# A hybrid attention and state-space layer on eight cores: states by two x tiles from high and low parts, latents split later, C tiles in fp32

## The chip, the cores and the metric

One Trainium2 chip, eight cores. Every core computes 128 of the 1024 output rows and does alone what it needs for them; no core waits for another. The metric is the device time of the slowest core in microseconds. Names used below: TensorE (PE in the rows, PEld its weight loads), VectorE (DVE), ScalarE (ACT), GpSimd (POOL), SyncE (SP, which issues most loads).

## The reference, cut to what matters

```python
u = x * (1 + scale) + shift              # scale, shift, gate from c @ w_ada + b_ada
q_lat, kv_lat, z_attn, xbc, dt_raw, z_ssm = split(u @ w_in)
xbc = silu(causal_depthwise_conv(xbc))   # 4 taps; x (1024), B (2*128), C (2*128)
# attention: latents rms-normed, q and k, v from them, rope, causal softmax
kv = (rms_norm(c_kv) @ w_kvb)
# state space, chunks of 128 tokens
states = einsum('bclgn,bclgr,bclgrp->bcgrpn', B, decay_to_end, x * dt)
y = y_diag + C @ previous_states * exp(a_cum) + x * d_skip
mixed = concat([o_attn * silu(z_attn), rms_norm(y * silu(z_ssm))]) @ w_out
out = layer_norm(ALPHA * x + gate * mixed)
```

All inputs and the output are float32; sequence 1024, model width 1024, 8 attention heads over a latent of 256, 16 state-space heads of 64 in two groups of state size 128.

## The kernel before, in words

**Precision.** Most products are taken in fp32r with each operand split into a high part (a rounding copy on ScalarE) and a low part (the value minus the high part). The helper `three` (lines 486 to 489) adds high times high, high times low and low times high: three matmuls in place of one. A few products are plain fp32: the states, `ssm_inside`, `absorb` and all transposes.

**Weight blocks.** Weights of 128 x 512 stream through a list of blocks: 8 of the first stage, 62 of the middle (`MID`), 3 of the query (`QB0`), the rest of the output projection (`WO0` on). Each goes through three places: a raw slot (3 of `raw`, 2 of `spare` in the middle, 4 of `more` at the end), loaded by SyncE (`weights`, line 375); a high part, copied by ScalarE (`high`, 918); a low part, subtracted by GpSimd (`low`, 466). High and low parts have 5 slots (`NSPLIT`); a block's slot is free when TensorE has used the block five before. A raw slot is free when its block's low part is done. Five low parts of the output projection are VectorE's. All queues run strictly in the order written.

**The middle stage.** `MID` holds 4 C blocks, then Z blocks (0.7 us of TensorE each, gates and query latent), and between them pairs of X blocks for the x tiles 2 to 7 (24 matmuls a block). `gaps` (line 676) says which smaller jobs TensorE does ahead of which block; `before` and `after` (1102 on) do the same for ScalarE. `AT_X[j, a]` is the place of half a of x tile j.

**First part.** VectorE makes the modulation and low parts of u; tiles of B and of x 0 and 1 are projected first, then the latents of eight chunks (`wkvh`, line 556 on). VectorE meanwhile runs, in this order (lines 1406 to 1423): the convolutions 0 to 3, each copy of a chunk's latents (`kv_copy`), B's tokens from their transposes (`b_tokens`), the rope angles, `c_conv_of` for the two C tiles, the last latent copy, the time steps, an inverse root, and then (1528 on) the weighted tokens of the x tiles, the scaling of the latents (1532), the masked product of C and B, segments and convolutions. `project_c` (543) makes the two C tiles behind chunks 5 and 6 with 24 matmuls of 132 columns each, from the split blocks, into banks 6 and 7.

**States.** For x tile j, `turn_x(j)` transposes 8 chunks, VectorE's `weighted(j)` (1463) writes the 7 earlier chunks, times decay and step, into `xw[:, j % 2]`, and `states(j)` (646) multiplies them with B's tokens: 7 fp32 matmuls of 128 columns into a quarter of bank 7. `keep_state` (1053) copies the result. X blocks of tile t wait for the tokens of tile t-2 (709) and for ScalarE's `own_x`.

**Latents.** ScalarE copies all scaled latents in one instruction to `ckh` (`latent_keys_high`, ahead of X tile 3); GpSimd takes the low parts `ckl` in four pieces between the weight blocks. They are used only in `values` (824). VectorE's `gate_part(0)` and SyncE's load of the mask wait for them too, as mask and `gacc` take the latents' place.

**Into the tail.** Behind the last X block TensorE does `states(6)`, the last query blocks, transposes, `turn_keys(3)`, `absorb(0)`, `turn_x(7)`, `ssm_inside(0)`, `absorb(1)`, `states(7)`, `ssm_inside(1)`, `absorb(2)` and `(3)`, and then scores, exponentials, transposed probabilities, values and output blocks, two heads at a time. ScalarE takes the table of the exponential, the high parts of output blocks 1 to 4, and then the first exponential (1180 to 1205). VectorE's order there: row maximum 0, the y additions, row maximum 1, the inverse root of y, then `turned_low(0)` and row maximum 2 (1615 to 1681). `scores(h)` waits for the maximum of head h-2, so the scores of head 4 for the third.

Of the kernel before, what the change touches and what calls it, by code (L numbers as in the profile page):

```python
# [16 lines left out]
F32 = mybir.dt.float32  # L17
# [69 lines left out]
NRAW, NSPLIT = 3, 5  # L87

# [10 lines left out]
def build_program(nc):  # L99
# [24 lines left out]
    with ctx:  # L124
# [64 lines left out]
        (mask, gacc), e2 = at(where["kvs"], [("mask", [P, S], F32), ("gacc", [P, D], F32)])  # L189
        assert e2 <= where["kr"]  # L190
        (qth, qtl), _ = at(where["kr"], [("qth", [P, 3, P], F32R), ("qtl", [P, 3, P], F32R)])
        (xo,), _ = at(where["kr"], [("xo", [P, D], F32)])
# [10 lines left out]

        (gd_h,), _ = at(where["gd"], [("gd_h", [P, SSM_H, P], F32R)])
# [25 lines left out]
        def both(i):  # L230
# [21 lines left out]
            "proj_evac", "conv_start", "conv_done", "silu_done"))  # L252
        c_evac, c_conv, c_silu, b_kept = sem("c_evac"), sem("c_conv"), sem("c_silu"), sem("b_kept")
# [85 lines left out]

        def split_to(b):  # L340

            q = b % NSPLIT
            return wh[:, q, 0:width(b)], wl[:, q, 0:width(b)]

        def split_done(eng, b):
# [3 lines left out]
            elif b in VECTOR_LOWS:  # L349
                eng.wait_ge(w_split_v, VECTOR_LOWS.index(b) + 1)  # L350
            else:
                eng.wait_ge(w_split, b + 1 - MID0 - sum(v < b for v in VECTOR_LOWS))
# [21 lines left out]
        def _(sp):  # L374
            def weights(b):
                if raw_before[b] is not None:
# [47 lines left out]
            sp.wait_ge(ck_split, 4)  # L424
# [4 lines left out]
            sp.wait_ge(st_ready, CH)  # L429
# [10 lines left out]
            sp.wait_ge(w_used, used(WO0 - 1))  # L440
# [10 lines left out]
        def _(pool):  # L451
# [14 lines left out]
            def low(b):  # L466
                hi, lo = split_to(b)
                pool.wait_ge(w_hi, b + 1)
                pool.tensor_tensor(lo, raw_of(b), hi.bitcast(F32), ALU.subtract).then_inc(w_split, 1)  # L469

            keys_at = {AT_X[j, 1] + 1: j - 3 for j in range(3, 7)}
            for m in range(len(MID)):
                low(MID0 + m)
                if m in keys_at:

                    r = keys_at[m]
                    pool.wait_ge(ck_hi, 1)
                    c = slice(2 * r, 2 * r + 2)
                    pool.tensor_tensor(ckl[:, c, :], kvs[:, c, 0:KVLAT], ckh[:, c, :].bitcast(F32), ALU.subtract).then_inc(ck_split, 1)
            for b in range(QB0, NBLK):  # L480
# [4 lines left out]
        def _(pe):  # L485
# [57 lines left out]
            def project_c(m):  # L543

                _, t, a = MID[m]
                h, l = split_to(MID0 + m)
                split_done(pe, MID0 + m)
                if a == 0:

                    pe.wait_ge(conv_done, 4)  # L550
                for i in range(4):
                    mm = three(bk(6 + t - XC0)[:, 0:P + TAPS], h[:, i * P:(i + 1) * P], l[:, i * P:(i + 1) * P],
# [1254 lines left out]
```

## Time and profile before

| | us |
|---|---|
| median of 3 runs | 330.59 (330.13 to 330.79) |
| the profiled execution, its own time | 331.19 |
| its span, first to last instruction, slowest core | 329.4 |
| spans of the eight cores | 328.5 to 329.4 |
| granted TensorE clock, mean of each core | 0.991 to 0.993 |

The span is what the trace shows; 1.8 us lie around it. A row of a timeline gives start and duration in us from the span's start, the engine, the line of the program, the operation, what it writes and reads, the shape, how many instructions are merged (x3), and in brackets the idle time ahead of it and what ended it. TensorE's durations overlap, so its work is read from starts. An fp32 matmul shows as two instructions.

### The profile page before, as it was taken

To read this page: it belongs to the slowest core of one execution; us is meant where nothing else is said; L and a number is where in the kernel's file an instruction comes from. 1 tells how busy PE (TensorE), PEld (TensorE's weight loads), DVE (VectorE), ACT (ScalarE), POOL (GpSimd) and SP (SyncE) were. 2 spreads that over 40 slices of the span, in tenths; PEclk is the share of its full clock that TensorE was granted. 3 is DMA by queue.
4 is the path that set the end of the run, shared out by engine and by line. 5 is a ranking of instruction groups with operands and counts; after the bars stand their busy time and mean duration, and the time that the engine had idled before them with its cause. 6 is when DMAs were issued, how large, how long until landed. Compare 5 with 4: busy or idle time off the path is not lost.

```text
span 329.4 us, 4722 instructions; the slowest of 8 cores (328.5 to 329.4 us)
## 1 busy us (share of the span) xinstructions
PE 316.6 (96%) x1766; PEld 274.1 (83%) x1766; DVE 222.1 (67%) x353; ACT 159.1 (48%) x275; POOL 130.7 (40%) x107
## 2 busy tenths in 40 slices
PE   8999899999999999999999999999999999999990
PEld 5877688989998888888888888889788989898970
DVE  0788887999776999672525533687795454363966
ACT  3233333954245475333587444473555372665740
POOL 1000000332054785666776565721510260739610
PEclk9999999999999999999999999999999999999997
DMA  7999998042043553354535455446499291568401
GB/s 141 325 319 320 328 314 303 13 126 59 0 103 79 174 109 120 99 159 120 142 93 117 139 122 133 101 155 237 99 245 307 71 260 31 164 187 223 130 0 64
DMA packets 21944, 51.32 MB, mean 156 GB/s; under 512 B 2465, under 2 KB 3873, under 8 KB 21666
## 3 DMA queue, kind: packets, MB, share of 16 engines
q1 hardware_dynamic: 20194, 44.91, 47.9%
q10 hardware_dynamic: 1728, 6.12, 6.4%
q8 instruction: 14, 0.23, 0.3%
q14 instruction: 8, 0.07, 0.1%
HBM read 50.50 MB, written 0.52 MB: 155 GB/s over the span
## 4 chain that ended last, share of the span: by engine, by line
PE 73%; DMA 13%; DVE 8%; SPq 2%; ACT 2%; issue 1%; DVEq 0%; ACTq 0%
PE banks L487 19%; PE banks L489 18%; PE banks L488 18%; DMA kv_raw<-w_kv 5%; DMA wada<-w_ada_rows 5%; DVE cx L1375 4%; PE banks L656 3%; DMA xin<-xt 3%; PE banks L641 2%; PE banks L821 2%; PE banks L762 1%; PE banks L740 1%; PE banks L798 1%; PE banks L797 1%; PE banks L843 1%; DVE wada L1284 1%
## 5 line engine op out<-in xcount | busy, mean ns | idle before, releaser
L469 POOL TENSOR_TENSOR wl<-raw,wh 128x512 fp32r<-128x512 f32 (+1 forms) x53 | 72.9, 1393 | 155.5 <-ACT wh L923 155.5
L923 ACT ACTIVATE wh<-raw 128x512 fp32r<-128x512 f32 (+1 forms) x63 | 37.0, 617 | 54.6 <-PE banks L489 29.9
L469 POOL TENSOR_TENSOR wl<-spare,wh 128x512 fp32r<-128x512 f32 (+1 forms) x26 | 34.1, 1324 | 29.3 <-ACT wh L923 29.3
L487 PE MATMUL banks<-uh,wh 128*128 128x512 f32 (+1 forms) x112 | 42.6, 380 | 0.0
L489 PE MATMUL banks<-uh,wl 128*128 128x512 f32 (+1 forms) x112 | 41.9, 374 | 0.0
L488 PE MATMUL banks<-ul,wh 128*128 128x512 f32 (+1 forms) x112 | 41.9, 374 | 0.0
L1375 DVE SCALAR_TENSOR_TENSOR cx<-banks,colv_sb,cx 128x1023 f32<-128x1023 f32 (+2 forms) x21 | 26.9, 1282 | 0.7
L1284 DVE CUSTOM_DVE_ANT_0 wada<-wada,crow,colv_sb 128x1024 f32<-128x1024 f32 x16 | 19.9, 1282 | 9.4 <-DMA wada<-w_ada_rows 9.4
L923 ACT ACTIVATE wh<-spare 128x512 fp32r<-128x512 f32 (+1 forms) x26 | 15.7, 619 | 19.8 <-PE banks L489 19.7
L528 PE MATMUL banks<-ul,wh 128*128 128x512 f32 x64 | 25.0, 391 | 0.0
L529 PE MATMUL banks<-uh,wl 128*128 128x512 f32 x64 | 24.9, 389 | 0.0
L489 PEld LDWEIGHTS banks<-uh,wl 128*128 128x128 f32 x112 | 21.1, 188 | 3.8
L488 PEld LDWEIGHTS banks<-ul,wh 128*128 128x128 f32 x112 | 21.1, 189 | 3.4
L487 PEld LDWEIGHTS banks<-uh,wh 128*128 128x128 f32 x112 | 21.1, 188 | 3.4
L487 PE MATMUL banks<-wkvh,uh 128*128 128x336 f32 x64 | 20.7, 323 | 0.3 <-DVE kvs L1382 0.3
L489 PE MATMUL banks<-wkvh,ul 128*128 128x336 f32 x64 | 20.3, 317 | 0.0
L488 PE MATMUL banks<-wkvl,uh 128*128 128x336 f32 x64 | 20.3, 316 | 0.0
L469 POOL TENSOR_TENSOR wl<-more,wh 128x512 fp32r<-128x512 f32 x13 | 17.7, 1383 | 3.5 <-ACT wh L923 3.5
L487 PE MATMUL banks<-pth,ckh 128*128 128x256 f32 x64 | 18.2, 284 | 0.0
L489 PE MATMUL banks<-pth,ckl 128*128 128x256 f32 x64 | 18.1, 283 | 0.0
L488 PE MATMUL banks<-ptl,ckh 128*128 128x256 f32 x64 | 18.1, 283 | 0.0
L1371 DVE TENSOR_TENSOR banks<-banks,colv_sb 128x21 f32<-128x21 f32 x9 | 1.6, 183 | 23.1 <-ACT cx L977 23.1
(259 smaller groups left out, 785.8 us busy)
## 6 DMA issues: line engine op xcount, KB each, us to landing
wada<-w_ada_rows SPq DMA_DIRECT2D x7, 1024.0 KB, 15.0
raw<-w_z SPq DMA_DIRECT2D x18, 256.0 KB, 3.5
raw<-w_out SPq DMA_DIRECT2D x16, 256.0 KB, 4.7
more<-w_out SPq DMA_DIRECT2D x16, 256.0 KB, 4.4
wgate<-w_gate ACTq DMA_DIRECT2D x8, 512.0 KB, 5.8
xin<-xt SPq DMA_DIRECT2D x7, 512.0 KB, 15.7
spare<-w_z SPq DMA_DIRECT2D x14, 256.0 KB, 3.0
raw<-w_xbc SPq DMA_DIRECT2D x9, 256.0 KB, 3.6
```

Of the source, the lines that this page charges most:

```text
L469: pool.tensor_tensor(lo, raw_of(b), hi.bitcast(F32), ALU.subtract).then_inc(w_split, 1)
L487: pe.matmul(dst, ah, bh, start=start, stop=False)
L488: pe.matmul(dst, ah, bl, start=False, stop=False)
L489: return pe.matmul(dst, al, bh, start=False, stop=stop)
L528: pe.matmul(bk(2 * t + n), h[:, t * P:(t + 1) * P], ul[:, k, c], start=False, stop=False)
L529: mm = pe.matmul(bk(2 * t + n), l[:, t * P:(t + 1) * P], uh[:, k, c], start=False, stop=k == KT - 1)
L641: mm = pe.transpose(bk(x_bank(j) + c // 4)[:, (c % 4) * P:(c % 4 + 1) * P], conv_tile(2 + j)[:, c * P:(c + 1) * P], ident[:])
L656: mm = pe.matmul(bk(7)[:, (j % 4) * P:(j % 4 + 1) * P], btok[:, c, g * P:(g + 1) * P], xw[:, j % 2, c, :], start=c == 0, stop=c == PRIOR - 1)
L821: mm = pe.transpose(bk(4 + q)[:, t * P:(t + 1) * P], sc[:, h % 2, kt * P:(kt + 1) * P], ident[:])
L923: act.activation(split_to(b)[0], raw_of(b), ACT.Copy).then_inc(w_hi, 1)
L1284: ins = dve.tensor_tensor_reduce(a, a, crow[:], 1.0, colv[:, col + k:col + k + 1], ALU.mult, ALU.add, accum_out=modc[:, 8 * part + k:8 * p ...
L1375: ins = dve.scalar_tensor_tensor(o, src[:, k:k + S] if i == 0 else src[:, 0:S - back], tap(k), o, ALU.mult, ALU.add)
```

## The change

**C tiles.** Each C tile is made by 8 fp32 matmuls from the raw weight slots and `u_own`, the own 132 tokens as the sum of u's high and low parts, which GpSimd makes in two instructions. Both tiles follow chunk 4, in banks 2 and 3. The four C blocks have no high and low parts any more, so the slots' numbering skips them (`split_turn`), and the loads that reuse their raw slots wait for TensorE instead (`DIRECT`).

**States.** B's tokens of the 7 chunks get high and low parts (`btok_h` on ScalarE behind `silu(2)`, `btok_l` on GpSimd), and so do the weighted tokens of each x tile (`tokens_high` on ScalarE, `tokens_low` on GpSimd; the last low part on VectorE). `states(i)` takes x tiles 2i and 2i+1 at once: 21 matmuls of 256 columns. They stand ahead of `AT_X[3,1]`, `AT_X[5,0]`, `AT_X[7,0]`, and behind `ssm_inside(1)`.

**Latents.** `latent_keys_high` moves behind `absorbed_high(3)`, its low parts behind the low part of output block 0. The parts of the tokens stand where `ckh` and `ckl` will be. Mask and `xo` swap places: the mask's load no longer waits for the low latents, `xo`'s does.

```diff
+DIRECT = range(MID0, MID0 + NC)
...
+        (u_own,), e2 = at(where["ckh"], [("u_own", [P, KT, P + TAPS], F32)])
+        (xw_h, btok_h), e2 = at(where["ckh"], [("xw_h", [P, 2, PRIOR, P], F32R), ("btok_h", [P, PRIOR, 2 * P], F32R)])
+        (xw_l,), _ = at(where["xw"], [("xw_l", [P, 2, PRIOR, P], F32R)])
+        (btok_l,), _ = at(where["btok"], [("btok_l", [P, PRIOR, 2 * P], F32R)])
...
+        def split_turn(b):
+            return b if b < MID0 else b - NC
...
             def weights(b):
+                if raw_before[b] in DIRECT:
+                    sp.wait_ge(w_used, used(raw_before[b]))
...
-            sp.wait_ge(ck_split, 4)
             sp.dma_start(mask[:], mask_in).then_inc(mask_in_s, 16)
...
-            sp.wait_ge(w_used, used(WO0 - 1))
+            sp.wait_ge(ck_split, 4)
             sp.dma_start(xo[:], xo_in).then_inc(xo_in_s, 16)
...
+            def tokens_of_b_low(g):
+                pool.wait_ge(bt_hi, g + 1)
+                c = slice(g * P, (g + 1) * P)
+                pool.tensor_tensor(btok_l[:, :, c], btok[:, 0:PRIOR, c], btok_h[:, :, c].bitcast(F32), ALU.subtract).then_inc(bt_split, 1)
+            def tokens_low(j):
+                pool.wait_ge(xw_hi, j + 1)
+                pool.tensor_tensor(xw_l[:, j % 2], xw[:, j % 2], xw_h[:, j % 2].bitcast(F32), ALU.subtract).then_inc(xw_split, 1)
+            tokens_at = {AT_X[3, 0] + 3: 0, AT_X[3, 0] + 5: 1}
+            tokens_at.update({AT_X[j + 1, 1] + NSPLIT: j for j in range(2, 7)})
+            pool.wait_ge(u_split, KT)
+            for q in range(2):
+                ks = slice(4 * q, 4 * q + 4)
+                pool.tensor_tensor(u_own[:, ks, :], uh[:, ks, S - P - TAPS:S].bitcast(F32), ul[:, ks, S - P - TAPS:S].bitcast(F32),
+                                   ALU.add).then_inc(own_ready, 1)
+            for m in range(NC, WO0 - MID0):
+                if m in tokens_at:
+                    tokens_low(tokens_at[m])
                 low(MID0 + m)
+                if m == NC:
+                    tokens_of_b_low(0)
+                    tokens_of_b_low(1)
+            low(WO0)
+            pool.wait_ge(ck_hi, 1)
+            for r in range(4):
+                c = slice(2 * r, 2 * r + 2)
+                pool.tensor_tensor(ckl[:, c, :], kvs[:, c, 0:KVLAT], ckh[:, c, :].bitcast(F32), ALU.subtract).then_inc(ck_split, 1)
...
+            def project_c(g):
+                if g == 0:
+                    pe.wait_ge(btr_evac, 2)
+                for a in range(2):
+                    b = MID0 + 2 * g + a
+                    pe.wait_ge(own_ready, a + 1)
+                    pe.wait_ge(w_in[raw_slot[b]], 16 * raw_turn[b])
+                    w = raw_of(b)
+                    for i in range(4):
+                        mm = pe.matmul(bk(2 + g)[:, 0:P + TAPS], w[:, i * P:(i + 1) * P], u_own[:, 4 * a + i, :],
+                                       start=a == 0 and i == 0, stop=a == 1 and i == 3)
+                    mm.then_inc(w_used, 1)
...
+            def states(i):
+                if i < 3:
+                    pe.wait_ge(xw_split, 2 * i + 2)
+                else:
+                    pe.wait_ge(xw_split, 2 * i + 1)
+                    pe.wait_ge(xw_last, 1)
...
                 for c in range(PRIOR):
+                    mm = three(dst, btok_h[:, c, g], btok_l[:, c, g], xw_h[:, :, c, :], xw_l[:, :, c, :], c == 0, c == PRIOR - 1)
...
             silu(2)
+            for g in range(2):
+                c = slice(g * P, (g + 1) * P)
+                act.wait_ge(btr_evac, 2 * g + 2)
+                act.activation(btok_h[:, :, c], btok[:, 0:PRIOR, c], ACT.Copy).then_inc(bt_hi, 1)
             act.wait_ge(ang_ready, 1)
...
             def latent_keys_high():
                 act.wait_ge(ck_ready, 1)
+                act.wait_ge(st_ready, CH // 2)
...
+            before(AT_X[3, 0] - 2, tokens_high, 0)
             before(AT_X[3, 0] - 2, own_x, 1)
-            before(AT_X[3, 0], keep_state, 0)
+            before(AT_X[3, 0], tokens_high, 1)
-            before(AT_X[3, 0], latent_keys_high)
+            for j in range(2, 7):
+                before(AT_X[j + 1, 1], tokens_high, j)
...
+            tokens_high(7)
             absorbed_high(1)
...
+            keep_state(3)
             absorbed_high(2)
             absorbed_high(3)
+            latent_keys_high()
             act.preload_act_table_set("exp_and_others")
...
             weighted(7)
             absorbed_low(0)
+            dve.wait_ge(xw_hi, CH)
+            dve.tensor_tensor(xw_l[:, 1], xw[:, 1], xw_h[:, 1].bitcast(F32), ALU.subtract).then_inc(xw_last, 1)
```

## Rows read from the trace of the kernel before

**Rows 1.** The page, part 1: busy us, share of the span and instructions by engine.
```profile
PE 316.6 (96%) x1766; PEld 274.1 (83%) x1766; DVE 222.1 (67%) x353; ACT 159.1 (48%) x275; POOL 130.7 (40%) x107
```

**Rows 2.** Busy time by stretch (us, TensorE, weight loads, VectorE, ScalarE, GpSimd, clock, DMA).
```profile
60.20:72.26 12.06, 11.55 (x73) 11.02 (x72) 11.78 (x14) 8.06 (x12) 5.76 (x3) 1.00 0.25 63
```

**Rows 3.** Timeline (start us, us, instruction [idle before]): first convolutions on VectorE, GpSimd beside them.
```profile
61.81 5.84 DVE L1375 SCALAR_TENSOR_TENSOR cx<-xr,colv_sb,cx 128x1024 f32<-128x1024 f32 x3
68.19 3.92 DVE L1375 SCALAR_TENSOR_TENSOR cx<-banks,colv_sb,cx 128x1023 f32<-128x1023 f32 x3
...
63.04 5.76 POOL L469 TENSOR_TENSOR wl<-raw,wh 128x512 fp32r<-128x512 f32 x3 [60.80 <-ACT wh L923]
```

**Rows 4.** Timeline: inverse roots on VectorE, and GpSimd's subtractions.
```profile
107.29 1.20 DVE L1358 SCALAR_TENSOR_TENSOR mx<-rr 128x8 f32<-128x8 f32 x1
242.61 0.17 DVE L1354 TENSOR_SCALAR yss<-yss 128x2 f32<-128x2 f32 x1
...
107.17 2.52 POOL L469 TENSOR_TENSOR wl<-spare,wh 128x512 fp32r<-128x512 f32 x2 [1.94 <-ACT wh L923]
127.43 1.32 POOL L469 TENSOR_TENSOR wl<-spare,wh 128x512 fp32r<-128x512 f32 x1 [4.36 <-ACT wh L923]
```

**Rows 5.** Timeline of TensorE: first matmul of one C tile, and the first behind it.
```profile
84.95 0.22 PE L487 MATMUL banks<-uh,wh 128*128 128x132 f32 x1
...
87.58 0.37 PE L487 MATMUL banks<-wkvh,uh 128*128 128x336 f32 x1
```

**Rows 6.** Timeline of TensorE: a states block, the values products, and what follows each.
```profile
118.96 1.72 PE L656 MATMUL banks<-xw,btok 128*128 128x128 f32 x14
120.43 0.48 PE L605 MATMUL banks<-gd_h,ones 128*128 128x512 f32 x1
...
253.85 0.28 PE L488 MATMUL banks<-ptl,ckh 128*128 128x256 f32 x1
...
259.48 0.40 PE L487 MATMUL banks<-wh,msh 128*128 128x512 f32 x1
```

**Rows 7.** Timeline of ScalarE and GpSimd: latents' copy, and up to the first exponential.
```profile
123.55 1.91 ACT L1093 ACTIVATE ckh<-kvs 128x2048 fp32r<-128x2048 f32 x1
...
231.95 1.28 ACT L1180 ACT_TABLE_LOAD   x1
...
237.75 0.64 ACT L923 ACTIVATE wh<-raw 128x512 fp32r<-128x512 f32 x1 [2.84 <-DMA raw<-w_out]
...
238.63 1.15 ACT L1195 ACTIVATE sc<-sc,nmx 128x1024 f32<-128x1024 f32 x1 [0.24 <-issue]
...
233.96 3.76 POOL L469 TENSOR_TENSOR wl<-raw,wh 128x512 fp32r<-128x512 f32 x3 [6.12 <-ACT wh L923]
```

**Rows 8.** Timeline of VectorE: angles, last latent copy, weighted tokens of tile 2.
```profile
87.86 0.43 DVE L1308 TENSOR_SCALAR cs<-cs 128x512 f32<-128x512 f32 x1
...
98.48 0.50 DVE L1382 COPY kvs<-banks 128x336 f32<-128x336 f32 x1
...
135.34 1.14 DVE L1470 TENSOR_TENSOR xw<-banks,wdec 128x512 f32<-128x512 f32 x2
```

**Rows 9.** Timeline of TensorE: first matmuls of X tile 2 and X tile 4.
```profile
100.72 0.39 PE L487 MATMUL banks<-uh,wh 128*128 128x512 f32 x1
...
141.08 0.48 PE L487 MATMUL banks<-uh,wh 128*128 128x512 f32 x1
```

**Rows 10.** Timeline of VectorE and TensorE: third quarter of the keys, fourth quarter's transposes.
```profile
218.52 0.74 DVE L1513 SCALAR_TENSOR_TENSOR ktl<-banks,colv_sb,kth 128x512 fp32r<-128x512 f32 x1
...
219.32 0.66 PE L622 MATMUL banks<-ident,kvs 128*128 128x128 f32 x4
```

**Rows 11.** Timeline of TensorE and VectorE: head 0's transposes, scores of head 4, third row maximum.
```profile
243.81 1.04 PE L821 MATMUL banks<-ident,sc 128*128 128x128 f32 x8
...
249.12 0.48 PE L487 MATMUL banks<-kth,qah 128*128 128x512 f32 x1
...
248.78 0.15 DVE L1602 TENSOR_SCALAR nmx<-mx 128x1 f32<-128x1 f32 x1
```

More of the change, by code:

```diff
@@ L351, in split_done @@
             else:
-                eng.wait_ge(w_split, b + 1 - MID0 - sum(v < b for v in VECTOR_LOWS))
+                eng.wait_ge(w_split, split_turn(b) + 1 - MID0 - sum(v < b for v in VECTOR_LOWS))
         def used(b):
@@ L375, in weights @@
             def weights(b):
-                if raw_before[b] is not None:
+                if raw_before[b] in DIRECT:
+                    sp.wait_ge(w_used, used(raw_before[b]))
+                elif raw_before[b] is not None:
                     split_done(sp, raw_before[b])
@@ L541, in turn_b @@
                 mm.then_inc(btr_ready, 1)
[L543 to L552, printed above, removed]
-                               uh[:, 4 * a + i, S - P - TAPS:S], ul[:, 4 * a + i, S - P - TAPS:S], a == 0 and i == 0, a == 1 and i == 3)
-                mm.then_inc(w_used, 1)
+            def project_c(g):
[10 more added lines that the diff above has]
+                    mm.then_inc(w_used, 1)
             for c in range(CH):
@@ L570, in _ @@
                     turn_b(c - 2)
-                if c in (5, 6):
-                    for m in range(2):
-                        project_c(2 * (c - 5) + m)
+                if c == 4:
+                    project_c(0)
+                    project_c(1)
             def misc(n):
                 if n == 0:
-                    pe.wait_ge(c_evac, 1)
+                    pe.wait_ge(conv_done, 4)
                 else:
@@ L764, in absorb @@
                 mm.then_inc(qa_ready, 1)
-            states(6)
             query(QB0, 2, 0)
@@ L777, in _ @@
             absorb(1)
-            states(7)
             turn_query(True, 0)
@@ L781, in _ @@
             ssm_inside(1)
+            states(3)
             absorb(2)
@@ L920, in high @@
                 if b >= NSPLIT:
-                    act.wait_ge(w_used, b - NSPLIT + 1)
+                    act.wait_ge(w_used, used(before_split(b)))
                 act.activation(split_to(b)[0], raw_of(b), ACT.Copy).then_inc(w_hi, 1)
@@ L1005, in _ @@
             last_tap(1)
-            for b in range(MID0, MID0 + 3):
-                high(b)
             last_tap(2)
@@ L1125, in _ @@
                 after(AT_X[j + 1, 1], last_tap, 3 + j)
-                after(AT_X[j + 2, 0], keep_state, j)
+                if j % 2:
+                    after(AT_X[j + 2, 0], keep_state, j // 2)
                 after(AT_X[j + 2, 0], silu, 3 + j)
```

90 lines of the change are left out of this document (49 added, 41 removed).

## The prediction

> **What bounds the kernel now.** I read part 1 of the page first, then stretches by busy time, then the timelines of each engine where the change touches it. TensorE is busy for 316.6 of the 329.4 us [rows 1], so an instruction taken from its queue shortens the run, unless TensorE waits for somebody there. The reader should see in the stretches that it hardly waits now: from 60.20 to 72.26 it lacks only 0.51 us [rows 2]. So two questions decide: how much work leaves TensorE, and whether the engines that prepare its operands keep pace. The second is the harder one, as VectorE and GpSimd hold each other up. VectorE's three taps of the first convolution, which read two SBUF operands, take 5.84 us while GpSimd runs three subtractions beside them; the same three taps from PSUM take 3.92 [rows 3]. The inverse roots, twelve small instructions one behind the other, show it best: one of 2 elements takes 0.17 us while GpSimd is idle, and one of 8 takes 1.20 as soon as GpSimd has started subtractions of 1.26 at 107.17 [rows 4]. It waits until the running GpSimd instruction ends, and so does the next.
>
> **TensorE's work.** A C tile takes 24 matmuls of 132 columns from 84.95 to 87.58 [rows 5], 2.63 us, two tiles 5.26. In their place come 16 fp32 matmuls, each two instructions. Nearest row: 14 fp32 instructions of 128 columns from 118.96 to 120.43, and the next fp32r matmul starts 0.09 us late, so 1.56 us or 0.111 each [rows 6]; 32 of them make 3.6, by bounds 0.105 (without the late start) and 0.115. Saved 1.6 to 1.7. The states were eight blocks of 1.56, 12.5 in all. Now they are four blocks of 21 fp32r matmuls of 256 columns; 47 such matmuls run from 253.85 to 259.48 [rows 6], 0.120 each, so 2.52 a block, 10.1 in all. Saved 2.4. The Trainium skill (TensorE: Matmul & The Clock Gate, Back-to-back issue gap) gives 262 cycles for 256 columns, 0.109 us; by that the four blocks would be 0.9 us shorter. The row has this operand order and counts here. Together 4.0 us leave TensorE, and the 0.5 of [rows 2] can go too, since the four C subtractions leave GpSimd while VectorE does the first convolution.
>
> **72 to 100 us.** The own tokens (two sums of 528 columns on GpSimd, about 1.3 each by [rows 4]) start when the last low part of u is done and hold VectorE's key weights up by 0.9; the first convolution then runs 1.9 faster. So VectorE is 0.9 to 1.0 early when it has copied B's second tokens. Then ScalarE copies their high part (896 columns, 1.0, between its 512- and 2048-column copies [rows 7]) and GpSimd takes the low part, 896/512 of 1.26, that is 2.2 us. The reduced angles, which ended at 88.29 [rows 8], stand on VectorE in just that time, all on SBUF operands, and wait 2.2. ScalarE is queued behind them (sine, squares, copy of the C tile), then C's convolution and the last latent copy. That copy ended at 98.98 [rows 8]; with 2.2 less 1.0 it ends at 100.2. The first block of x tile 2 waits for it (line 707). TensorE would be there at 98.6 (100.72 [rows 9] less 1.6 and 0.5), so its gain shrinks to 0.5.
>
> **100 to 148 us.** VectorE's queue from that copy to the weighted tokens of tile 2 (end 136.48) took 37.5 us [rows 8], with hardly a pause. X tile 4's first block cannot start until behind these: ScalarE's new high copy (1.0), GpSimd's new low part (2.2), and the low part of that block's own weights (1.3), all queued in this order; with latencies 4.6. From below, VectorE takes as long as before: 100.2 + 37.5 + 4.6 = 142.3, 1.2 later than the 141.08 of [rows 9]. From above, each meeting waits a whole GpSimd instruction. The root now begins in the moment the five subtractions begin, so five of its instructions wait where three did and the token weights one: 1.2 more. The scaling of the latents meets the weights of tile 3: 1.3. And where GpSimd stood idle 4.36 us up to 127.43 [rows 4], it now has low tokens of tiles 0 and 1 and four weight blocks to do, while VectorE has 14 two-operand instructions: 3.6 more. Sum 6.1 to 6.3, X tile 4 at 148.6, 7.5 later. The rows that I have for single meetings lie at the upper end, but not every one meets a fresh instruction, and TensorE being late spreads GpSimd's work; I take the middle, 4.3 later. TensorE waits on the way, at segments for the masked CB product and at the first states for the low tokens; both lie inside this. From there to the end of X tile 7 TensorE bounds again: three old blocks (4.7) against two new ones (5.0), 0.4 more. The later low tokens lie beside the second X blocks, where GpSimd had pauses.
>
> **The tail.** Dropping the seventh states block gives nothing: TensorE then waits for the last convolution and the keys behind it, which end at 219.26, and it starts at 219.32 [rows 10]. The last new block, 2.52, stands where one of 1.56 stood: 1.0 later. Moving the latents costs more. ScalarE's 1.91 copy [rows 7] now follows the absorbed queries, and GpSimd's four subtractions (5.1) stand ahead of the low part of the second output block. That low part frees the slot of the fifth block's load, for which ScalarE stands waiting (2.84 us up to 237.75) ahead of the first exponential at 238.63. The low part began 2.0 after the absorbed copy's end (table at 231.95, low at 233.96 [rows 7]); now 1.9 + 5.1 = 7.0 after, and 1.0 from the states: the exponential starts 6.0 later, at 244.6. Behind it on ScalarE are the squares; both are about 1.3, so VectorE's root, which began at 242.61 [rows 4], begins at 247.2. From there to the third row maximum's end at 248.93 are 6.3 us [rows 11]: 253.5. The scores of head 4 started at 249.12, 0.2 behind that maximum, so they are 4.6 later. With the y additions held up by the same subtractions I take 5.0, bounds 4.0 and 6.0. Loads and low parts of the output weights slip with GpSimd, at no cost, as they are first used behind the values products, at 259.48 [rows 6]. The mask no longer waits for the latents, and xo does instead: both land long before use, so nothing; were xo late, the loads queued behind it on SyncE (output blocks 9 on) would slip by its wait, some 1 us, under the same cover.
>
> **Sum.** 4.3 + 0.4 + 5.0 = 9.7 later. The profiled execution took 331.19, 329.4 of span and 1.8 around it: 340.9. It is 0.6 above the median 330.59, so 340.3.
>
> **Rivals.** *Whole waits.* Every meeting of a two-operand VectorE instruction with GpSimd costs the whole GpSimd instruction, as in [rows 4]; then 7.5 instead of 4.3 applies: 343.5. Against it: an instruction that arrives late waits less. Chance 0.25. The Trainium skill (SBUF — State Buffer, Who interferes with whom) has the rule behind it: with two SBUF inputs VectorE excludes GpSimd's reads, and the first to issue holds the port for its whole instruction; [rows 3, 4] agree, and this change adds GpSimd work where VectorE has none to spare. *Only the tail.* If the tokens of tile 2 come in time, TensorE keeps 1.6 and 0.5, and 1.8 for six old blocks (9.4) against three new (7.6), until X tile 7, then loses 5.0: 331.7. For it: none of this stage's waits reached TensorE before. Against it: VectorE's queue was late enough then. Chance 0.17. *Only the middle.* If TensorE does not feel the late exponential (it was done at 239.9, and TensorE turned its result at 243.81 [rows 11]), the tail costs the 1.0 of the last block and 0.1 of waits: 336.4. Chance 0.10. *Faster.* TensorE's own queue stays last everywhere, because the low parts fall into GpSimd's pauses. In the middle that decides itself when the weighted tokens of tile 2 end by 132.2, 4.6 ahead of TensorE's own arrival at X tile 4, 136.8 (141.08 less 2.1 and less the 2.2 of three old blocks against one new); they ended at 136.48 [rows 8]. Then 3.9 less 1.1 is gained: 327.8. For it: TensorE's 96% and GpSimd's 40% [rows 1]. Chance 0.08. *Not as said.* The moving operand is two pieces of 128 columns; if each is paced as the 132-column matmuls, 0.11 a piece, the blocks take 4.6 and nothing is saved: up to 8.6 more, 349. Chance 0.04.
>
> **Numbers.** The forecast itself has 0.36; with it whole waits (0.25), the tail (0.17) and the middle (0.10) lie from 331.5 to 344.5. Left out are the faster case, the operand in pieces and what exceeds the bounds. A measurement here can tell about 0.2%, 0.66 us. Faster by more: 0.08. Within: 0.05, out of the tail case, whose bounds begin at 330.7. Slower: 0.87.
>
> **What would show it.** Right: TensorE idle ahead of the first block of X tile 2, the segments and above all X tile 4 (released by GpSimd's wl); VectorE's small root instructions at 1.2 us in a row; first exponential 9 us or more after the absorbed copies, ScalarE waiting there for the load of w_out; states 2.5 us a block and C tiles 1.8 each. Wrong: TensorE without gaps to 212 us, X tile 4 before 139, or the turned probabilities of head 0 without a wait.

## The result, and the profile after

The changed kernel takes 344.86 us (median; 344.14 to 345.58, one disturbed run left out), the kernel before 330.45 in the same rounds: a ratio of 1.0431, 95% interval 1.0419 to 1.0443, 14.4 us slower. The forecast was 340.3 with a range up to 344.5, so the measured time lies above the range. The profiled execution took 344.14, its span 342.3.

Part 1 of the page after, against [rows 1]: TensorE is busy 2.4 us longer although work has left its queue.

```profile
PE 319.0 (93%) x1722; PEld 272.8 (80%) x1722; DVE 231.1 (68%) x354; ACT 164.8 (48%) x277; POOL 148.0 (43%) x114
```

The eight largest waits of TensorE behind 60 us, changed kernel (waiting line, whom it waits for: us in total, times, longest). Before, three waits of 0.2 to 0.3 stood here.

```profile
PE banks L530 <- POOL wl L491: 3.1, 2, 2.8
PE banks L875 <- ACT sc L1260: 1.8, 1, 1.8
PE banks L649 <- DVE bct L1542: 1.8, 1, 1.8
PE banks L530 <- DVE kvs L1447: 1.6, 1, 1.6
PE banks L666 <- DVE ktl L1578: 1.4, 1, 1.4
PE banks L875 <- DVE ptl L1698: 1.0, 1, 1.0
PE banks L530 <- ACT xs L1106: 0.7, 1, 0.7
PE banks L530 <- DVE nmx L1669: 0.7, 1, 0.7
```

The timeline of TensorE, changed kernel: the two C tiles, the first matmuls of X tile 2, one states block and what follows it, X tile 4, the scores of head 4.

```profile
79.43 2.86 PE L596 MATMUL banks<-u_own,raw 128*128 128x132 f32 x24
82.13 1.06 PE L596 MATMUL banks<-u_own,spare 128*128 128x132 f32 x8
...
98.87 0.47 PE L530 MATMUL banks<-uh,wh 128*128 128x512 f32 x1 [1.57 <-DVE kvs L1447]
...
129.75 0.28 PE L530 MATMUL banks<-xw_h,btok_h 128*128 128x256 f32 x1
...
132.26 0.40 PE L649 MATMUL banks<-gd_h,ones 128*128 128x512 f32 x1
...
144.74 0.79 PE L530 MATMUL banks<-uh,wh 128*128 128x512 f32 x1 [2.78 <-POOL wl L491]
145.33 0.63 PE L531 MATMUL banks<-ul,wh 128*128 128x512 f32 x1
145.75 0.63 PE L532 MATMUL banks<-uh,wl 128*128 128x512 f32 x1
...
260.41 0.57 PE L530 MATMUL banks<-kth,qah 128*128 128x512 f32 x1 [0.67 <-DVE nmx L1669]
260.78 0.63 PE L531 MATMUL banks<-ktl,qah 128*128 128x512 f32 x1
261.21 0.63 PE L532 MATMUL banks<-kth,qal 128*128 128x512 f32 x1
```

Read the starts. Behind the wait at 144.74 the matmuls follow each other at 0.42 to 0.43 us; before, the same instruction took 0.39 to 0.48 [rows 9] and they followed at 0.23. The same happens at 260.41. Busy time by stretch tells why (us, then TensorE, weight loads, VectorE, ScalarE, GpSimd; the clock stands third from the end):

```profile
119.00:124.50 5.50, 4.66 (x12) 3.42 (x13) 5.39 (x9) 3.74 (x6) 5.50 (x5) 0.69 0.33 97
144.70:149.00 4.30, 4.26 (x12) 3.42 (x13) 4.09 (x8) 1.20 (x3) 4.30 (x4) 0.61 0.43 121
149.00:154.00 5.00, 5.00 (x24) 4.15 (x23) 2.20 (x9) 1.90 (x3) 1.83 (x2) 1.00 0.49 161
260.40:264.20 3.80, 3.79 (x10) 2.97 (x11) 2.05 (x3) 2.20 (x4) 0.00 (x0) 0.55 0.99 323
```

In the first, second and last stretch the granted clock is between half and 0.7, that is 1.2 instead of 2.4 GHz for most of it, and TensorE had stood idle just before. Three such stretches, some 1.5 us longer each than at the full clock, are most of why TensorE is busier with 4.0 us less work.

The slowest core of the profile after is core 5, of the profile before core 3, which came to the latents' matmuls 0.80 later than core 5 and to X tile 2 1.01 later. So the table sets core 5 against core 5 (starts of TensorE's work, us), beside the shifts that the prediction's steps add up to.

| | before | after | shift | forecast |
|---|---|---|---|---|
| latents, first matmul | 59.40 | 59.36 | 0.0 | 0 |
| X tile 2, first half | 99.71 | 98.87 | -0.8 | -0.5 |
| X tile 4, first half | 140.07 | 144.74 | +4.7 | +4.3 |
| X tile 4, second half | 148.93 | 155.13 | +6.2 | +4.3 |
| last X half | 205.89 | 213.18 | +7.3 | +4.7 |
| fourth quarter of the keys | 218.31 | 225.61 | +7.3 | +4.7 |
| scores of head 4 | 248.11 | 260.41 | +12.3 | +9.7 |
| transposes of head 2 | 263.77 | 277.68 | +13.9 | +9.7 |
| end of TensorE's work | 320.24 | 334.14 | +13.9 | +9.7 |

The misses stand in two lines: from X tile 4's first half to its second (+1.5), and from head 4's scores to head 2's transposes (+1.6). Both are stretches at half clock.

VectorE, changed kernel, against [rows 3, 4, 8]: reduced angles, the first instruction of C's first convolution, the last latent copy, an inverse root's first and fifth waiting instruction and the fifth's repetition behind GpSimd's work, scaling of the latents, rotated keys, weighted tokens of tile 2.

```profile
83.28 3.95 DVE L1371 SCALAR_TENSOR_TENSOR cs<-turns,cs 128x512 f32<-128x512 f32 x3
...
91.86 0.51 DVE L1461 TENSOR_SCALAR xrc<-xrc,colv_sb 128x3 f32<-128x3 f32 x1 [0.70 <-ACT xrc L1045]
...
98.23 0.50 DVE L1447 COPY kvs<-banks 128x336 f32<-128x336 f32 x1
...
105.61 1.14 DVE L1421 TENSOR_SCALAR rr<-mx 128x8 int32<-128x8 int32 x1
...
110.50 1.22 DVE L1423 SCALAR_TENSOR_TENSOR mx<-rr 128x8 f32<-128x8 f32 x1
...
112.16 0.17 DVE L1423 SCALAR_TENSOR_TENSOR mx<-rr 128x8 f32<-128x8 f32 x1
...
115.34 3.38 DVE L1597 TENSOR_TENSOR kvs<-kvs,rr 128x2048 f32<-128x2048 f32 x1
...
128.66 4.70 DVE L1516 TENSOR_TENSOR k_tmp<-kvs,cs 128x256 f32<-128x256 f32 x4
133.40 2.40 DVE L1521 TENSOR_TENSOR kr<-k_tmp 128x256 f32<-128x256 f32 x4
...
139.16 1.14 DVE L1535 TENSOR_TENSOR xw<-banks,wdec 128x512 f32<-128x512 f32 x2
```

ScalarE and GpSimd in the tail, changed kernel, against [rows 7]: the latents' copy, the fifth output block with its wait, the first exponential; the latents' four low parts and the output blocks behind them.

```profile
238.88 1.91 ACT L1154 ACTIVATE ckh<-kvs 128x2048 fp32r<-128x2048 f32 x1
...
250.64 0.63 ACT L977 ACTIVATE wh<-raw 128x512 fp32r<-128x512 f32 x1 [6.87 <-DMA raw<-w_out]
...
251.55 1.15 ACT L1260 ACTIVATE sc<-sc,nmx 128x1024 f32<-128x1024 f32 x1 [0.28 <-issue]
...
240.87 5.03 POOL L522 TENSOR_TENSOR ckl<-kvs,ckh 128x512 fp32r<-128x512 f32 x4 [7.05 <-ACT ckh L1154]
245.85 6.97 POOL L491 TENSOR_TENSOR wl<-raw,wh 128x512 fp32r<-128x512 f32 x4
```

### The profile page after: what moved, and what is told of

It is laid out like the page before. It is cut to its first block, busy times and chain, and to the rows that moved or that the text cites. A ratio compares the mean times of both kernels' runs of the same rounds, so it can differ in the third digit from the quotient of the medians.

```text
span 342.3 us, 4642 instructions; the slowest of 8 cores (339.5 to 342.3 us)
## 1 busy us (share of the span) xinstructions
PE 319.0 (93%) x1722; PEld 272.8 (80%) x1722; DVE 231.1 (68%) x354; ACT 164.8 (48%) x277; POOL 148.0 (43%) x114
## 4 chain that ended last, share of the span: by engine, by line
PE 46%; DVE 28%; DMA 13%; ACT 5%; POOL 3%; issue 2%; SPq 2%; ACTq 0%; DVEq 0%
PE banks L530 12%; PE banks L531 12%; PE banks L532 12%; DMA xin<-xt 8%; DMA kv_raw<-w_kv 5%; DVE cx L1440 5%; DVE cxk L1440 2%; PE banks L875 2%; POOL ckl L522 1%; POOL wl L491 1%; DVE k_tmp L1516 1%; PE banks L685 1%; DVE gd_l L1550 1%; DVE cs L1371 1%; DVE bct L1466 1%
## 5 line engine op out<-in xcount | busy, mean ns | idle before, releaser
L491 POOL TENSOR_TENSOR wl<-raw,wh 128x512 fp32r<-128x512 f32 (+1 forms) x50 | 68.0, 1377 | 76.4 <-ACT wh L977 76.4
L977 ACT ACTIVATE wh<-raw 128x512 fp32r<-128x512 f32 (+1 forms) x60 | 35.3, 616 | 48.8 <-DMA raw<-w_first 22.4
L530 PE MATMUL banks<-uh,wh 128*128 128x512 f32 x96 | 39.9, 415 | 5.4 <-POOL wl L491 3.1
L531 PE MATMUL banks<-ul,wh 128*128 128x512 f32 x96 | 38.7, 403 | 0.0
L532 PE MATMUL banks<-uh,wl 128*128 128x512 f32 x96 | 38.5, 402 | 0.0
L530 PEld LDWEIGHTS banks<-uh,wh 128*128 128x128 f32 x96 | 18.8, 196 | 10.4 <-POOL wl L491 4.9
L509 POOL TENSOR_TENSOR u_own<-uh,ul 128x528 f32<-128x528 f32 x2 | 2.6, 1335 | 52.8 <-DVE ul L1393 52.8
L571 PE MATMUL banks<-ul,wh 128*128 128x512 f32 x64 | 25.0, 391 | 0.0
L572 PE MATMUL banks<-uh,wl 128*128 128x512 f32 x64 | 24.9, 389 | 0.0
L532 PEld LDWEIGHTS banks<-uh,wl 128*128 128x128 f32 x96 | 18.8, 196 | 4.2
L531 PEld LDWEIGHTS banks<-ul,wh 128*128 128x128 f32 x96 | 18.8, 196 | 3.6
L500 POOL TENSOR_TENSOR xw_l<-xw,xw_h 128x896 fp32r<-128x896 f32 x7 | 15.3, 2181 | 6.9 <-ACT xw_h L1115 6.9
```

The source lines that it names most:

```text
L500: pool.tensor_tensor(xw_l[:, j % 2], xw[:, j % 2], xw_h[:, j % 2].bitcast(F32), ALU.subtract).then_inc(xw_split, 1)
L530: pe.matmul(dst, ah, bh, start=start, stop=False)
L531: pe.matmul(dst, ah, bl, start=False, stop=False)
L532: return pe.matmul(dst, al, bh, start=False, stop=stop)
L571: pe.matmul(bk(2 * t + n), h[:, t * P:(t + 1) * P], ul[:, k, c], start=False, stop=False)
L572: mm = pe.matmul(bk(2 * t + n), l[:, t * P:(t + 1) * P], uh[:, k, c], start=False, stop=k == KT - 1)
```

## The experiments

Ratios are to the kernel before on the same chip, with their 95% interval; the changed kernel stands at 1.043. Where a step between two places of TensorE's queue is given, it is the median over the eight cores.

**1. The clock behind the waits.** A first run filled four waits, and a second, beside the changed kernel on one chip, six. The throwaway matmuls, whose results nobody reads, write a part of an output bank (PSUM) that is free then.

```diff
+def spin(bank, a, v, count):
+    for _ in range(count):
+        pe.matmul(bk(bank)[:, 2 * P:4 * P], a, v, start=True, stop=True)
...
+if m == AT_X[4, 0]:
+    misc(M_SEG[2])
+    spin(6, uh[:, 0, 0:P], uh[:, 0, 0:2 * P], 18)      # second run: 30
 split_done(pe, b)
```

> Edit: throwaway matmuls of 256 columns, whose results nobody reads, fill TensorE's waits: 18 ahead of X tile 4 (2.1 us), 14 and 7 ahead of the turned probabilities of heads 0 and 1, 4 ahead of head 4's scores. Theory (an idle TensorE loses half its clock for some 3.5 us): the waits end when they did, but the matmuls behind them run at 0.23 us instead of 0.43 a piece; 1.5 after X tile 4 and 1.6 after head 4's scores come back: 341.8. Rival (the matmuls behind the waits are slow for another reason, such as the loads running then): 344.9 or somewhat more.

Measured: 1.0446 (1.0371 to 1.052), no gain in the time. In its profile seven cores kept the clock behind X tile 4, which four of eight did in the changed kernel; core 5 needed 8.86 from the first to the second half, as before, where the changed kernel needed 10.39. But core 7 came to X tile 4 earlier, stood idle for 2.2 us behind the 18 matmuls, fell, and was the slowest. In two of the four runs core 6 took 346 to 347 us at a mean clock of 0.977; no trace of them is kept. The mechanism was seen, the time was not won; so both kernels ran again, side by side.

> The changed kernel itself, beside the next run on the same chip. Theory (the clock falls to half behind long waits, on a number of cores that varies): the ratio to the kernel before is 1.043 again within 0.003, and most cores show one to three stretches of 0.43 us per matmul, each 1.5 us long in all.

> Edit: as in the run with the filled waits, with 30 throwaway matmuls ahead of X tile 4 instead of 18, and 14 and 5 more ahead of the segments and X tile 3. Theory (the 4.6 us by which the forecast fell short are 1.5 us for each fall of the clock, and the slowest of eight cores has two that no later wait takes up): no core shows a slow stretch, all eight come within 1.5 us of each other, and the time is 2 to 3 us under the run beside it. Rival (the falls are on cores and at places where they do not count, the shortfall is VectorE's and GpSimd's): less than 1 us under it, whatever the clock.

Measured: the changed kernel 1.047 (1.0442 to 1.0497), 346.2 us; with every wait filled 1.0347 (1.0328 to 1.0366), 341.9 us. More work on TensorE, and 4.3 us less. The cores' spans draw together, 338.0 to 340.2 in place of 338.2 to 344.4; the median core gains only 1.5. Timeline of TensorE with every wait filled, at X tile 4:

```profile
140.86 3.75 PE L542 MATMUL banks<-uh 128*128 128x256 f32 x30
145.40 0.50 PE L530 MATMUL banks<-uh,wh 128*128 128x512 f32 x1 [0.79 <-POOL wl L491]
145.74 0.40 PE L531 MATMUL banks<-ul,wh 128*128 128x512 f32 x1
145.98 0.39 PE L532 MATMUL banks<-uh,wl 128*128 128x512 f32 x1
```

Busy time by stretch of the same run, behind X tile 4 and behind the scores of head 4:

```profile
145.40:149.70 4.30, 4.30 (x19) 3.57 (x20) 4.09 (x8) 1.11 (x3) 4.30 (x4) 1.00 0.61 144
259.80:263.60 3.80, 3.72 (x16) 3.07 (x17) 2.01 (x4) 2.22 (x4) 0.00 (x0) 1.00 1.01 342
```

X tile 4 starts no earlier than in the changed kernel and loads run at the same time, but the clock stays whole. On all eight cores it is 1.00 from 144 to 150; in the changed kernel beside it six cores had 0.50 to 0.72. That tells the clock from the rival: some 4 us of the time of the slowest core are the clock's.

**2. X tile 4's place in the queues.**

```diff
-tokens_at.update({AT_X[j + 1, 1] + NSPLIT: j for j in range(2, 7)})
+tokens_at.update({AT_X[j + 1, 1] + NSPLIT + 1: j for j in range(2, 7)})
...
-    before(AT_X[j + 1, 1], tokens_high, j)
+    after(AT_X[j + 1, 1], tokens_high, j)
```

> Edit: the token halves of x tiles 2 to 6 go behind the first X block's own weights, on ScalarE and on GpSimd. Theory (the order of the queues and the clock behind the wait): the wait of 2.8 us ahead of X tile 4 goes, TensorE starts it as soon as its own Z blocks end, about 142.0 instead of 144.74, and 145 to 150 keeps the full clock, 1.5 more; 344.9 becomes about 340.6, and X tile 5 and what follows keep that gain. Rival (VectorE itself is late, the order is innocent): the weights of tile 4 come late all the same, or the first states block waits for its tokens instead, and the time stays within 1 us of 344.9.

Measured: 1.0436 (1.0391 to 1.0482), unchanged. The theory held at its place: from X tile 3's second half to X tile 4 TensorE took 8.30 instead of 11.22, then 8.78 at the full clock instead of 9.65. All of it went back: from the latents to the fourth quarter of the keys TensorE took 165.6 in both. The second states block now waits 1.5 for its tokens, and the third as long; the second on the slowest core:

```profile
161.59 0.39 PE L530 MATMUL banks<-xw_h,btok_h 128*128 128x256 f32 x1 [1.49 <-POOL xw_l L500]
```

**3. The tail.**

```diff
-latent_keys_high()
 act.preload_act_table_set("exp_and_others")
 for i in range(1, NSPLIT):
+    if i == NSPLIT - 1:
+        latent_keys_high()
     high(WO0 + i)
...
-low(WO0)
+for b in range(WO0, WO0 + NSPLIT):
+    low(b)
+pool.wait_ge(y_norm, 2)
 pool.wait_ge(ck_hi, 1)
```

> Edit: the high part of the latents goes into ScalarE's wait for the fifth output block, their four low parts behind the scaling of y on GpSimd. Theory (the four subtractions ahead of the second output block hold the first exponential): the exponential moves from 251.6 to about 247.4, the wait ahead of the turned probabilities of head 0 (1.8) goes, head 4's scores move from 260.4 to about 256.9, and with no long wait there the clock stays up, 1.6 more: 344.9 becomes about 339.8. Rival (the late exponential is off the path; the loss behind 226 us is the wide states block and the clock): 1 us or less.

Measured: 1.0295 (1.0265 to 1.0326), 341.2 us. From the first scores to the first exponential 7.88 instead of 13.57 (before: 7.62), from the first scores to head 4's 18.1 instead of 22.4 (before: 18.1). So the place of the latents' copy and of their four subtractions, moved together here, and not the width of the last states block, made the tail's loss; moving them gives all but the block's own 0.8 back.

**4. Who makes VectorE late.** One run leaves the new subtractions out, GpSimd's nine and VectorE's one, and TensorE takes the high parts in place of the low ones: it has as many matmuls, but its states lack the low parts, so it serves for timing alone. Another moves what stands in VectorE's queue.

```diff
-tokens_of_b_low(0); tokens_of_b_low(1); tokens_low(tokens_at[m])
-dve.tensor_tensor(xw_l[:, 1], ...)
...
-mm = three(dst, btok_h[:, c, g], btok_l[:, c, g], xw_h[:, :, c, :], xw_l[:, :, c, :], ...)
+mm = three(dst, btok_h[:, c, g], btok_h[:, c, g], xw_h[:, :, c, :], xw_h[:, :, c, :], ...)
```

> Edit, on the changed kernel: GpSimd's low parts of the tokens and of B are left out (TensorE runs the same matmuls, with the high part in their place). Theory (VectorE is held up because GpSimd has this new work beside it): the reduced angles take 2.2 instead of 3.95, the rotated keys 3 to 4 us instead of 8.6, the tokens of tile 2 end by 136 to 137 instead of 140.3, and X tile 4 starts without a wait or with less than 0.5: 344.9 becomes about 340. Rival (only the place in GpSimd's queue costs, VectorE is late for its own reasons): the tokens of tile 2 still end after 139, X tile 4 starts 2.1 earlier at most.

Measured: 1.022 (1.020 to 1.0241), 337.3 us, more than the 5 us expected. VectorE in that run, same work as shown above:

```profile
83.17 2.15 DVE L1366 SCALAR_TENSOR_TENSOR cs<-turns,cs 128x512 f32<-128x512 f32 x3
...
124.91 1.42 DVE L1511 TENSOR_TENSOR k_tmp<-kvs,cs 128x256 f32<-128x256 f32 x4
126.36 2.53 DVE L1516 TENSOR_TENSOR kr<-k_tmp 128x256 f32<-128x256 f32 x4
...
135.56 1.14 DVE L1530 TENSOR_TENSOR xw<-banks,wdec 128x512 f32<-128x512 f32 x2
```

The angles and the first half of the rotated keys run at their own length, the tokens of tile 2 end at 136.7 instead of 140.3, and X tile 4 starts without a wait on this core (0.53 on three others). The second half, 2.53, still meets GpSimd's weights.

```diff
 c_conv_of(0)
-c_conv_of(1)
 kv_copy(7)
+c_conv_of(1)
...
-dve.tensor_tensor(v, v, rr..., ALU.mult).then_inc(ck_ready, 1)   # ahead of cb_masked()
...
 weighted(3)
+dve.tensor_tensor(v, v, rr..., ALU.mult).then_inc(ck_ready, 1)
```

> Edit, on the changed kernel: VectorE scales the latents only behind the tokens of tile 3, and copies the last latents ahead of C's second convolution. Theory (VectorE's queue, 2.1 to 3.4 us too long there, makes TensorE wait at X tile 2, the segments, X tile 3 and X tile 4): the waits of 1.6, 1.8 and 0.7 go and with them the half clock behind the third; the last X tile starts some 4 us earlier, as X tile 4 still sits behind its predecessor's tokens; with the tail as it was, 344.9 becomes about 341. Rival (those waits are not VectorE's, or are absorbed at X tile 4 in any case): within 1 us of 344.9.

Measured: 1.0368 (1.0346 to 1.0391), 342.6 us. The waits at X tile 2 and at the segments went (latents to X tile 2: 37.78 instead of 39.49), 0.75 stayed at X tile 3, and X tile 4 took most of the gain, as expected:

```profile
142.56 0.79 PE L530 MATMUL banks<-uh,wh 128*128 128x512 f32 x1 [3.58 <-POOL wl L491]
```

**5. All of it mended, and what is left.** The orders of 3 and 4 together, and of 2 only the tokens of tile 2.

> Edit: the order of the run above, the tokens of tile 2 alone behind the first block of X tile 4, and the latents as in the run with the latents later. Theory (three places in the order make the loss: VectorE's, X tile 4's place behind the tokens, the latents' place ahead of the output blocks): no wait over 1 us between 98 and 226 us, no half clock, the tail 0.9 longer than before; TensorE keeps some 3 us of the 4.0 less 0.9: 328.5 to 330, at or under the kernel before. Rival (GpSimd and VectorE lack the time whatever the order): the waits come back at the states blocks, 335 or more.

Measured: 1.0189 (1.0165 to 1.0213), 336.1 us: the rival's side. TensorE reached X tile 4 in 8.89 from X tile 3's second half (changed kernel: 11.22) and kept the clock there, and then waited at the second states block for the tokens of tile 3. On the slowest core, VectorE and GpSimd ahead of it:

```profile
149.06 1.21 DVE L1427 SCALAR_TENSOR_TENSOR mx<-yss 128x1 f32<-128x1 f32 x1
150.31 1.22 DVE L1428 TENSOR_TENSOR mx<-mx,yss 128x1 f32<-128x1 f32 x1
...
155.92 3.08 POOL L500 TENSOR_TENSOR xw_l<-xw,xw_h 128x896 fp32r<-128x896 f32 x1 [4.41 <-ACT xw_h L1117]
...
159.05 0.39 PE L532 MATMUL banks<-xw_h,btok_h 128*128 128x256 f32 x1 [2.18 <-POOL xw_l L500]
```

Two more runs ask whether that is order or capacity. The first:

```diff
-AT_X[3, 1]: [states(0), segments(1), turn_x(2)], AT_X[5, 0]: [states(1), turn_rope_keys(0)],
+AT_X[3, 1]: [segments(1), turn_x(2)], AT_X[3, 1] + 1: [states(0)],
+AT_X[5, 0]: [turn_rope_keys(0)], AT_X[5, 1]: [states(1), segments(3), turn_x(4)],
```

> Edit, on the run with all mended: the first and the second wide states block stand one X block or one weight block later in TensorE's order, with their copies. Theory A (order: tokens are late by 1 to 4 us at these two places and nowhere else): the waits of 0.8 and 2.2 and the half clock behind the second go, 336.1 becomes about 331, still not under 330.1. Theory B (capacity: VectorE and GpSimd have too little time from 100 to 160 us, whatever TensorE does first): the wait appears at the next thing made by VectorE, and the time stays at 335 to 336.

Measured: 1.0228 (1.0186 to 1.0269), no faster; the two intervals overlap. The waits moved on to X tile 4 (2.65 on the slowest core, for ScalarE's copy behind the tokens of tile 2) and to X tile 5 (3.0, for a weight block's low part): Theory B. The second leaves the low parts out of the mended run, as in experiment 4:

> Edit, on the run with all mended: GpSimd's low parts of the tokens and of B are left out, as before with the high part in their place in TensorE's matmuls. Theory A (GpSimd's new subtractions beside VectorE are what is left of the loss): the second states block starts without a wait and without the half clock behind it, 336.1 becomes 331 to 332, the tail's 0.9 and TensorE's unrecovered half of 4.0 being the rest. Theory B (the copies of the tokens on ScalarE and VectorE's own order are what is left): 334 or more.

Measured: 0.9972 (0.9959 to 0.9985), 330.6 us, faster than the kernel before by 0.3%. So of the changed kernel's loss about 8 us lie in the order. The 7 us between the mended run and this one are the low parts'. They act in two ways that the run takes away together: VectorE's tokens of tile 3 end 3.6 earlier, and the second states block, which now has no subtraction ahead of it, starts 5.4 earlier (medians, counted from the latents). About two thirds there are VectorE held up, the rest is the subtraction's own place in the chain.

**6. The C part alone.** 

> Edit: the kernel before, with the C part of the change alone (own tokens summed, C tiles in fp32 from unsplit weights); states and latents as before. Theory: no states parts meet VectorE, so TensorE keeps what the C tiles and the idle stretch give, 1.6 + 0.5, all the way: 330.5 becomes about 328.4, with no wait over 0.5 us. Rival (the two token sums and the earlier five subtractions upset VectorE's queue as well): the gain is lost at X tile 2 or 4, 330.5 or more.

Measured: 0.9993 (0.998 to 1.0006). Latents to X tile 2 take 38.05 instead of 40.27, so the 2.2 are there; 0.5 go back ahead of the segments, which wait for the mask, and 0.9 ahead of X tile 3, which waits for ScalarE's copy, and the rest doesn't show in the time. Moving VectorE's scaling behind the mask and the tokens of tile 1:

> Edit: the C part alone, with VectorE scaling the latents behind the mask and the tokens of tile 1 instead of ahead of them. Theory (the 2.2 us that the C part gave were given back at the segments and X tile 3, 1.4 of them to waits for the mask and for the copy behind the tokens of tile 1): these two waits go, 331.2 becomes about 329.6. Rival (VectorE's queue is as long in any order, and the wait moves on to X tile 4): 331.

Measured: 1.0023 (0.9996 to 1.0051). Both waits went: from X tile 2 to the segments 19.80 and from there to X tile 3 0.55 (before: 19.71 and 0.55). A new one came on some cores at the states of tile 2, 2.1 us on the slowest: the wait moved on, as the rival has it, though not as far as X tile 4. Behind the tokens of tile 2, then, with and without the C part:

```diff
 weighted(2)
+dve.tensor_tensor(v, v, rr..., ALU.mult).then_inc(ck_ready, 1)   # was ahead of cb_masked()
...
-before(AT_X[3, 0], latent_keys_high)
+after(AT_X[4, 0], latent_keys_high)
```

> Edit: the C part alone, with VectorE scaling the latents behind the tokens of tile 2 (their split on ScalarE and GpSimd one X tile later). Theory (TensorE has 2.2 us in hand at X tile 2 and loses them only where VectorE's 2.3 us of scaling stand ahead of something that it waits for): no wait at the segments, X tile 3, the states of tile 2 or X tile 4; all 2.2 arrive: 330.1 becomes about 328, faster by 0.6 to 0.7%. Rival (VectorE is full, the wait only moves on): 330 or more.

> Edit: the kernel before, C tiles as they were, with the same later scaling of the latents as in the run above. Both theories: TensorE has no wait in the kernel before that this could remove, so 330.1 stays within 0.2%; if it gets faster by 0.3% or more, the gain of the run above is the order's and not the C part's.

Measured: 0.9997 (0.9976 to 1.0018) with the C part, 0.9993 (0.9984 to 1.0003) without. With it TensorE took 156.7 from the latents to the fourth quarter of the keys, where before it took 158.9: the 2.2 arrive at 217 us. There the cores part: some wait for the load of the absorbing weights, which lands 7.1, 7.6 and 8.6 us after its issue on cores 0, 4 and 1. TensorE on the slowest core:

```profile
220.14 1.16 PE L786 MATMUL banks<-qnt,wkt 128*128 128x128 f32 x8 [1.40 <-DMA wkt<-w_kt]
```

The first absorbed queries later:

```diff
 turn_keys(3)
-absorb(0)
 turn_query(False, 1)
 turn_x(7)
 ssm_inside(0)
+absorb(0)
 absorb(1)
```

> Edit: on the C part alone with the latents late, the first absorbed queries stand behind the first half of the inner products, 3.6 us later in TensorE's order. Theory (the 2.2 us of the C tiles arrive whole at 217 us and are lost there because the load of the absorbing weights, 7 to 8.6 us behind the last X block, is waited for by the core where it takes longest): no wait for that load on any core, 328.5 to 329.5 where the kernel before takes 330.5 to 331.5, faster by 0.5%. Rival (the spread over the cores is the loads' from the start on and stays): faster by 0.2% or less.

Measured: 0.9953 (0.9939 to 0.9967), 328.9 us where the kernel before takes 330.3 and the changed one 346.2 on the same chip: faster than both. The waits of its slowest core behind 60 us:

```profile
PE banks L875 <- DVE og L1729: 0.3, 1, 0.3
PE banks L665 <- ACT cx L1006: 0.3, 1, 0.3
PE banks L764 <- DVE ktl L1534: 0.3, 1, 0.3
```

The later absorbed queries weren't tried on the old C tiles; but the kernel before has no wait for that load on any of its eight cores, so the move has nothing to remove there.

## Why the prediction missed

**TensorE's work: right.** The C tiles take 3.52 (79.43 to 82.95; forecast 3.6), a states block 2.51 (129.75 to 132.26; 2.52), and the 0.5 of [rows 2] is gone.

**72 to 100 us: right, one size off.** From u's last low part to the end of the latent weights' low part VectorE took 5.55 instead of 4.64 (median of the cores), the 0.9 of the forecast. The first convolution ran 1.91 faster, and the angles waited 1.8 more (2.15 to 3.95) where the forecast had 2.2. From the angles the delay went the forecast way, through ScalarE: on core 5 its sine and its copy of the C tile came 0.74 later than before, C's convolution waited 0.70 for that copy, and the last latent copy ended 0.8 later (98.73; before 97.96 on this core) where the forecast had 1.2. X tile 2 waited for it because it stands behind C's second convolution; the run with VectorE's order changed shows that.

**100 to 148 us: right in place, its terms off against each other.** Five instructions of the root waited, 1.14 to 1.22 each, as forecast; the scaling waited 1.1 (forecast 1.3). The rotated keys took 7.1 instead of 2.9; the segments' parts behind the first took 6.4 instead of 8.5, as GpSimd had nothing to do beside the last four (it stood idle for 6.86 up to 141.37). The whole queue took 41.6 instead of 37.5, 4.1 more, where my middle was 3.1 and my upper end 6.2. The way from the tokens to X tile 4 took 4.44 (4.61 before on this core). So X tile 4 came 0.8 + 4.1 - 0.2 = 4.7 later on core 5, forecast 4.3. That a middle between two bounds came so near is in part luck: too much at the copy and too little in the queue partly cancelled. The run without low parts shows the cause. The Trainium skill (SBUF — State Buffer, Who interferes with whom) says that the one that issues first holds the shared port for its whole instruction; the traces agree: the same instruction of the root takes 1.22 beside GpSimd (110.50) and 0.17 when GpSimd has ended (112.16), and the angles go from 2.15 to 3.95 and, without GpSimd's instruction, back to 2.15.

**148 to 212 us: short by 0.7 beside the clock.** Two blocks of 2.5 against three of 1.56 is what the table shows but for 1.5 at half clock and two waits that I did not have: one for a low part at X tile 6, 0.53 by the starts (183.39 to 184.28, where the four transposes between take 0.36), and 0.13 ahead of the last X half.

**The tail: right up to head 4's scores.** The fourth quarter of the keys still waits for the third's low part (1.4 now), so the dropped block gave nothing; the last block costs 0.8 (forecast 1.0). The first exponential is at 251.55, that is 245.3 without the 6.3 by which the fourth quarter of the keys lies behind its place in the rows of before (225.61 against 219.32); forecast 244.6. From the fourth quarter of the keys to head 4's scores 34.8 us instead of 29.8: 5.0, as forecast.

**The step that failed** is in the middle stage and in the sum: "TensorE waits on the way, ...; both lie inside this", and likewise the waits of the tail, which the sum takes at the 5.0 of their own lengths. Every wait was priced at its own length. The runs showed a second price: where TensorE has stood idle, the granted clock may fall to 1.2 GHz, and the eight or nine matmuls behind it take 1.5 us more. A fall ahead of a later wait costs nothing: the one at 120 us, clock 0.69, ended in the wait at X tile 4. With every wait filled TensorE took 11.59 instead of 12.97 from X tile 3's first half to its second, and then 12.81 instead of 11.22 to X tile 4. Two falls on core 5 have no wait behind them that takes them up, 1.5 + 1.6 = 3.1 of the 4.2 by which its end is later than forecast; the rest is 0.4 at X tile 4 and 0.7 up to the keys. In the time it weighs more, 4.3 us in experiment 1, as the slowest of eight cores counts and the falls differ from core to core and from run to run. With every wait filled, the time is 341.9 on a chip where the forecast's 9.7 would give 340.0. Of the 1.9 left, about 1.4 lie ahead of the fourth quarter of the keys, which TensorE reached 6.05 later than before (median of the cores, from the latents on) where the forecast had 4.7. The Trainium skill (TensorE: Matmul & The Clock Gate, Back-to-back issue gap) gives N / 1.2 ns between matmuls at the lower clock, 427 ns for 512 columns; the trace agrees, 145.33 to 145.75 to 146.18. I had used that section for the matmuls' own length only.

Of the rivals, "whole waits" came nearest by its number but not by its mechanism: the meetings cost 4.1, two thirds of the whole. "Only the middle" falls with experiment 3, "only the tail" and "faster" with the table; "not as said" with the states block of 2.51.

## What to carry to other kernels

A wait put into the queue of the engine that bounds costs its length and may cost the clock behind it; count about 1.5 us more for each long wait that no later wait takes up, and with eight cores the time is that of the core on which such falls count most. Before giving GpSimd work that lies "beside", look at what VectorE does on SBUF operands in that time: here some 20 us of new subtractions cost some 7 us, more than the 4 us of matmuls that they saved. A gain on the bounding engine arrives only if each engine that feeds it is early by as much at every meeting, down to the last load: the C tiles' 2.2 us needed two moves elsewhere before 1.4 of them were seen.

## What was not expected of the hardware

The clock does not follow the length of one wait. In the changed kernel core 0 stood idle for 3.46 us ahead of X tile 4 and kept the full clock; core 5 stood idle for 2.78 and lost it. In the run with four waits filled cores 1 and 7 both stood idle for 2.19 ahead of X tile 4; core 7 lost the clock and core 1 kept it. On core 5 of the changed kernel a wait of 1.80 ahead of head 0's transposes left the clock whole, while 0.97 and 0.67 around head 1's transposes were followed by a fall. An instruction of VectorE that reads a single tensor waited for GpSimd too: the TENSOR_SCALAR at 105.61, 1.14 for 8 elements. And 74 more matmuls whose results nobody reads made the kernel 4.3 us faster.
